# The first up linear in seven products, with weight sums made in SBUF by accumulating DMAs, and the down linear by chunk and then by block

## The edit

The matrix product of the up linear is cut in two along the tokens, along the 1,024 inputs, and along the outputs (up features, gate features), and done in seven products of half the size in each direction (Strassen's scheme in the form with chained sums) in place of eight. Two blocks of 128 features are a group; a product of a group is four chunks deep, two blocks wide and 256 tokens long, and takes one 128x1024 tile. 11 groups by 7 products are 77 tiles, where there were 44. The activations' sums and differences are made once. The weight sums grow in place in SBUF: product 1's tile is quarter 0, and after its split an accumulating DMA adds quarter 1 to the same place for product 5, then quarter 3 for product 6, then quarter 2 for product 4; likewise product 3's tile grows into product 7's. Products 2, 3, 7 and 4 go on in the bank of 1, 5, 6 and 7, once ScalarE has copied or VectorE has subtracted what is in it. Five split tiles are kept instead of three.

The activations `a` are now split after the up linear. The down linear takes 14 of its 22 chunks with all eight output blocks in eight banks, one 128x1024 tile to a chunk; then the other eight chunks block by block, the last three blocks by halves. The accumulating DMAs for the second block's sums start later.

```diff
+UP_GROUPS = FC // 2
+UP_KEPT = 5
+DOWN_WIDE = 14
+DOWN_FULL = 5
+DOWN_HALVED = (5, 6, 7)
+DOWN_AHEAD = 4
+def up_order():
+    order = [(1, 0), (1, 1), (1, 2), (2, 0), (2, 1), (2, 2), (5, 0), (5, 1), (3, 0), (6, 0), (3, 1), (7, 0), (6, 1), (4, 0),
+             (5, 2), (7, 1), (3, 2), (4, 1), (6, 2)]
+    for g in range(3, UP_GROUPS - 1):
+        order += [(1, g), (7, g - 1), (2, g), (5, g), (4, g - 1), (3, g), (6, g)]
+    g = UP_GROUPS - 1
+    return order + [(1, g), (7, g - 1), (5, g), (4, g - 1), (3, g), (6, g), (2, g), (7, g), (4, g)]
...
 # TensorE
+            def up_chunk(n, j):
+                product, g = UP_ORDER[n]
+                if j == 0:
+                    up_ready(n)
+                (hi, lo), (in_hi, in_lo), b = tile_of(W["up"] + n), up_inputs(product), up_bank(product, g)
+                for block in range(2):
+                    w, dst = slice((4 * block + j) * P, (4 * block + j + 1) * P), bank[b][:, block * HALF:(block + 1) * HALF]
+                    first = product in (1, 5, 6) and block == 0 and j == 0
+                    e.matmul(dst, hi[:, w], in_hi[:, j, :], start=first, stop=False, skip_group_check=True)
+                    e.matmul(dst, lo[:, w], in_hi[:, j, :], start=False, stop=False, skip_group_check=True)
+                    done = e.matmul(dst, hi[:, w], in_lo[:, j, :], start=False, stop=(j == KC // 2 - 1), skip_group_check=True)
+                if j == KC // 2 - 1:
+                    done.then_inc(s_used, 1)
...
+            down_chunk(0, 0, DOWN_AHEAD)
+            up_product(len(UP_ORDER) - 1)
+            down_chunk(0, DOWN_AHEAD, KC)
+            for k in range(1, DOWN_WIDE):
+                down_chunk(k, 0, KC)
...
 # ScalarE
+            def up_centre(g):
+                e.wait_ge(*s_gate_before.at(g + 1))
+                e.wait_ge(*s_gate_after.at(g + 1))
...
+                for i in range(2):
+                    f = 2 * g + i
+                    e.activation(normed[:, i, :], exact[:, i, :], ACT.Identity, scale=col("ffn_conv_w", 3 * f + 1),
+                                 bias=col("ffn_conv_b", f)).then_inc(s_up_centre, 1)
...
+            def up_step(n):
+                product, g = UP_ORDER[n]
+                e.wait_ge(s_used, W["up"] + n + 1)
+                src = in_two(bank[up_bank(product, g)][:, :])
+                if product == 1:
...
+                    e.activation(first_kept(g), src, ACT.Copy).then_inc(s_first.sem, 1)
+                elif product == 5:
...
+                    e.activation(in_two(fifth[:, g % 2, :]), src, ACT.Copy).then_inc(s_fifth.sem, 1)
+                if n < len(UP_ORDER) - 1:
+                    prepare(W["up"] + n + UP_KEPT + 1)
+                if n and UP_ORDER[n - 1][0] == 7:
+                    up_silu(UP_ORDER[n - 1][1])
+                if product == 7:
+                    up_centre(g)
...
 # VectorE
+            def up_step(n):
...
+                if product == 4:
+                    e.tensor_tensor(act, first_kept(g), src, ALU.subtract).then_inc(s_up_after.sem, 1)
+                if n and UP_ORDER[n - 1][0] == 7:
+                    up_conv(UP_ORDER[n - 1][1])
+                if product == 6:
...
+                    e.tensor_tensor(gate_before, src, first_kept(g), ALU.subtract).then_inc(s_less_first.sem, 1)
+                if product in (3, 6) and n == max(UP_AT[(3, g)], UP_AT[(6, g)]):
...
+                    e.tensor_tensor(gate_before, gate_before, third, ALU.add).then_inc(s_gate_before.sem, 1)
+                if product == 7:
+                    e.tensor_tensor(gate_after, src, first_kept(g), ALU.subtract).then_inc(s_less_seventh.sem, 1)
...
+                    e.tensor_tensor(gate_after, gate_after, in_two(fifth[:, g % 2, :]), ALU.add).then_inc(s_gate_after.sem, 1)
+                if n >= 2 and UP_ORDER[n - 2][0] == 7:
+                    act_before(UP_ORDER[n - 2][1])
+                if product == 4:
...
+                    e.tensor_tensor(act, act, normed[:, :, AFTER], ALU.mult).then_inc(s_act_after.sem, 1)
+                if n < len(UP_ORDER) - 1:
+                    low(W["up"] + n + UP_KEPT + 1)
...
+            act_before(UP_GROUPS - 1)
+            split = 1
+            for k in range(DOWN_WIDE):
+                while split < min(FC, 2 * k + 4):
+                    a_split_lo(split)
+                    split += 1
...
 # GpSimd's queue
+            def onto(n, place, there, quarter, g):
+                e.wait_ge(s_lo, W["up"] + n + 1)
+                e.dma_start(place, io["w_up4"][quarter, g, :, :], accum_op=ALU.add).then_inc(there.sem, 16)
+            for n, (product, g) in enumerate(UP_ORDER):
+                if product == 1:
+                    onto(n, chain_place(g % 3), s_chain_sum[g % 3], 1, g)
+                elif product == 5:
+                    onto(n, chain_place(g % 3), s_chain_sum[g % 3], 3, g)
+                elif product == 6:
+                    onto(n, chain_place(g % 3), s_chain_sum[g % 3], 2, g)
+                elif product == 3:
+                    onto(n, side_place(g % 2), s_side_sum[g % 2], 1, g)
...
-                    e.wait_ge(s_used, W["up"] + 20 + 2 * (PER_PRODUCT * n + i))
+                    e.wait_ge(s_used, W["down"] + 4 + 2 * (PER_PRODUCT * n + i))
```

More of the change, by code:

```diff
@@ L125, in block, with apart @@
             at += n
+    def apart(self, group, count):
+        self.first.setdefault(group, len(self.tile_load))
+        self.tile_load += [None] * count
+        self.where += [(0, 0, SLOT)] * count
     def wide(self, group, name, t):
@@ L151, in load_order @@
         l.block("full1", "w_out", o)
[L152 to L155, removed]
+    l.apart("up", len(UP_ORDER))
+    for k in range(DOWN_WIDE):
+        l.tile("down", io["w_down_wide"][k, :, :], D, k, 1)
+        if l.n_rows < 4 * KC and k >= 2:
             l.row()
     for o in range(KC):
-        l.block("down", "w_ffn_down", o)
+        l.tile("down", io["w_down_rest"][o, :, :], (FC - DOWN_WIDE) * P, DOWN_WIDE, FC - DOWN_WIDE)
     for o in range(2 * AC):
@@ L1137, in tensor_program @@
[L1137 to L1146, removed]
@@ L1147, in tensor_program, with up_ready @@
-            turn = (turn + KC - 1) % 6
-            def down_half(half):
-                b, tok = (turn + half) % 6, HALVES[half]
-                free(b)
[L1155 to L1165, removed]
+            def up_ready(n):
+                product, g = UP_ORDER[n]
+                if product == 1:
+                    if g < 3:
+                        free(up_bank(product, g))
+                    else:
+                        e.wait_ge(*s_act_before.at(g - 2))
+                elif product == 2:
+                    e.wait_ge(*s_first.at(g + 1))
+                elif product == 5:
+                    if g < 2:
+                        free(up_bank(product, g))
+                    else:
+                        e.wait_ge(*s_gate_before.at(g - 1))
+                elif product == 3:
+                    e.wait_ge(*s_fifth.at(g + 1))
+                elif product == 6:
+                    if g < 2:
+                        free(up_bank(product, g))
+                    else:
+                        e.wait_ge(*s_up_after.at(g - 1))
+                elif product == 7:
+                    e.wait_ge(*s_less_first.at(g + 1))
+                else:
+                    e.wait_ge(*s_less_seventh.at(g + 1))
+                if g == 0 and product > 2:
+                    n_parts = {5: KC // 2, 6: KC, 3: KC + 2, 7: KC + 4, 4: KC + 8}[product]
+                    e.wait_ge(*h_two.hi.at(KC + n_parts))
+                    e.wait_ge(*h_two.lo.at(KC + n_parts))
@@ new lines, in up_product @@
+            def up_product(n):
+                for j in range(KC // 2):
+                    up_chunk(n, j)
+            for j in range(KC // 2):
+                e.wait_ge(*h_two.hi.at(j + 1))
+                e.wait_ge(*h_two.lo.at(j + 1))
+                up_chunk(0, j)
+                up_chunk(1, j)
+                if j == 1:
+                    second_sum(1)
+            second_spread(1)
+            up_product(2)
+            e.wait_ge(*h_two.hi.at(KC))
+            e.wait_ge(*h_two.lo.at(KC))
@@ new lines, in tensor_program @@
+            for n in range(3, len(UP_ORDER) - 1):
+                up_product(n)
+            last = UP_GROUPS - 1
+            freed[up_bank(1, last - 2)], freed[up_bank(1, last - 1)], freed[up_bank(1, last)] = (
+                s_act_before.at(last - 1), s_act_before.at(last), s_act_before.at(last + 1))
+            freed[up_bank(6, last - 1)], freed[up_bank(6, last)] = s_up_after.at(last), s_up_after.at(last + 1)
+            freed[up_bank(5, last - 1)], freed[up_bank(5, last)] = s_gate_before.at(last), s_gate_before.at(last + 1)
@@ new lines, in down_product, with down_ready, down_chunk @@
+            def down_product(o, w, k, tile, first, last):
+                hi, lo = tile
+                dst, in_lo = in_two(bank[DOWN_BANK[o]][:, :]), in_two(a_lo[:, k, :])
```

(145 more changed lines are left out.)

416 lines of the change are left out of this document (321 added, 95 removed).

## What the kernel has to compute

```python
def _conv_ffn(h, w_up, conv_w, conv_b, w_down):
    gate, up = jnp.split(h @ w_up, 2, axis=-1)        # (512, 1024) @ (1024, 2 * 2816)
    gate = _dwconv(gate, conv_w, conv_b)              # 3 taps over the tokens
    return (jax.nn.silu(gate) * up) @ w_down          # (512, 2816) @ (2816, 1024)

        h2 = _modulate(_rmsnorm(x, norm2_g[l]), mod_l[3], mod_l[4])
        x = x + mod_l[5] * _conv_ffn(h2, ffn_w_up[l], ffn_conv_w[l], ffn_conv_b[l], ffn_w_down[l])
    return _rmsnorm(x, final_norm_g)
```

## The kernel as it stood

| | |
|---|---|
| median of 3 runs | 1345.2 us |
| span of the profiled execution | 1344.0 us |
| TensorE matmul busy | 1328.5 us (99%), 6,892 matmuls |
| TensorE weight load busy | 1105.3 us (82%) |
| VectorE busy | 826.2 us (61%) |
| ScalarE busy | 628.5 us (47%) |
| GpSimd busy | 54.6 us (4%) |
| DMA | 193.46 MB, mean 144 GB/s |
| up linear: its weight loads are issued | from 248.5 to 487.3 us |
| down linear: its weight loads are issued | from 491.5 to 610.8 us |

### Its profile

How to read it: one execution, slowest core, us unless ns; L and a number is a source line. 1 busy time by engine, 2 the same in 40 slices (tenths; PEclk the granted TensorE clock), 3 DMA queues, 4 the chain that set the end, 5 groups by cost and what they waited for, 6 DMA issues and landing times.

```text
span 1344.0 us, 17461 instructions
## 1 busy us (share of the span) xinstructions
PE 1328.5 (99%) x6892; PEld 1105.3 (82%) x6892; DVE 826.2 (61%) x1171; ACT 628.5 (47%) x911; POOL 54.6 (4%) x73
## 2 busy tenths in 40 slices
PE   9999999999999999999999999999999999999998
PEld 7787877888888888889988778788898888888886
DVE  5679875685554443334535544444877866666897
ACT  6646768453333333223424555333734333434764
POOL 0000000000001111111000000000000500000000
PEclk9999999999999999999999999999999999999999
DMA  9834412323357677776232212233604625333764
GB/s 375 312 124 149 147 49 86 136 95 141 141 188 190 176 191 178 197 187 170 90 110 66 76 63 71 71 95 116 197 17 168 263 94 141 110 97 115 220 205 139
DMA packets 55152, 193.46 MB, mean 144 GB/s; under 512 B 6368, under 2 KB 8672, under 8 KB 53664
## 3 DMA queue, kind: packets, MB, share of 16 engines
q1 hardware_dynamic: 46448, 156.04, 34.8%
q0 software_dynamic: 8624, 36.31, 10.8%
HBM read 184.46 MB, written 28.05 MB: 158 GB/s over the span
## 4 chain that ended last, share of the span: by engine, by line
PE 92%; DVE 4%; ACT 2%; issue 1%; DMA 0%; SPq 0%; DVEq 0%; ACTq 0%
PE banks L681 25%; PE banks L685 25%; PE banks L682 25%; PE banks L1438 3%; PE banks L1437 3%; PE banks L1436 3%; PE banks L1002 1%; PE banks L845 1%; PE banks L856 1%; PE banks L985 1%; PE banks L848 1%; PE banks L1257 1%; PE banks L1293 1%; DVE w_lo L2079 1%; PE banks L973 1%
## 5 line engine op out<-in xcount | busy, mean ns | idle before, releaser
L681 PE MATMUL banks<-h_hi,w_hi 128*128 128x512 f32 (+1 forms) x1248 | 469.7, 378 | 1.0 <-DVE w_lo L2079 0.5
L682 PE MATMUL banks<-h_hi,w_lo 128*128 128x512 f32 (+1 forms) x1248 | 465.2, 374 | 0.0
L685 PE MATMUL banks<-h_lo,w_hi 128*128 128x512 f32 (+1 forms) x1248 | 460.4, 375 | 0.8 <-DVE h_lo L2433 0.2
L2079 DVE TENSOR_TENSOR w_lo<-raw_w,w_hi 128x1024 fp32r<-128x1024 f32 (+2 forms) x215 | 252.4, 1180 | 238.5 <-ACT w_hi L1474 238.3
L1474 ACT ACTIVATE w_hi<-raw_w 128x1024 fp32r<-128x1024 f32 (+2 forms) x215 | 214.6, 1003 | 193.2 <-PE banks L685 168.7
L681 PEld LDWEIGHTS banks<-h_hi,w_hi 128*128 128x128 f32 x1248 | 234.8, 188 | 47.7 <-issue 6.1
L682 PEld LDWEIGHTS banks<-h_hi,w_lo 128*128 128x128 f32 x1248 | 235.0, 188 | 40.5
L685 PEld LDWEIGHTS banks<-h_lo,w_hi 128*128 128x128 f32 x1248 | 231.4, 188 | 44.9 <-DVE h_lo L2433 1.7
L681 PE MATMUL banks<-a_hi,w_hi 128*128 128x512 f32 (+1 forms) x198 | 72.5, 366 | 0.0
L682 PE MATMUL banks<-a_hi,w_lo 128*128 128x512 f32 (+1 forms) x198 | 72.3, 365 | 0.0
L685 PE MATMUL banks<-a_lo,w_hi 128*128 128x512 f32 (+1 forms) x198 | 72.3, 365 | 0.0
(11 more groups left out here) (353 smaller groups left out, 1911.6 us busy)
## 6 DMA issues: line engine op xcount, KB each, us to landing
raw_w<-in_w_ffn_up SPq DMA_DIRECT2D x44, 512.0 KB, 4.4
raw_w<-in_w_up SPq DMA_DIRECT2D x44, 512.0 KB, 4.0
down_sums<-in_w_down POOLq DMA_DIRECT2D x40, 512.0 KB, 5.3
raw_w<-down_sums SPq DMA_DIRECT2D x25, 512.0 KB, 4.2
raw_w<-in_ada_rows SPq DMA_DIRECT2D x24, 512.0 KB, 4.1
early<-in_ada_turned SPq DMA_DIRECT2D x8, 1024.0 KB, 17.9
raw_w<-in_w_gates SPq DMA_DIRECT2D x16, 512.0 KB, 3.2
raw_w<-in_w_ffn_down SPq DMA_DIRECT2D x16, 448.0 KB, 4.1
```

The lines of the kernel that those rows point to most:

```text
L681: e.matmul(dst, lhs_hi, rhs_hi, start=first, stop=False)
L682: e.matmul(dst, lhs_lo, rhs_hi, start=False, stop=False)
L685: return e.matmul(dst, lhs_hi, rhs_lo, start=False, stop=last)
L2079: e.tensor_tensor(lo[:, 0:n], raw[:, i % RAW, 0:n], hi[:, 0:n].bitcast(F32), ALU.subtract).then_inc(s_lo, 1)
```

## On the chip

The kernel now needs 1.0% more time.

The kernel became slower: 1358.8 us in the median of 4 runs (1356.2 to 1361.3) against 1345.2 us, a ratio of 1.0101 with a 95% interval of 1.0087 to 1.0115. The profiled execution has a span of 1357.0 us (1344.0 before). The forecast was 1325 us.

A forecast was written before the change was run, and what follows sets the result against it. It took TensorE to bound both linears of the first block. 1345.2 - 24.8 (matmuls saved) + 4 (handoff) - 0.5 (more hidden) = 1324, with 1 us allowed 1325 us; range 1318 to 1336 in 8 cases of 10.

The forecast's parts named there:

- The work saved: Up linear: 1,056 matmuls at 222 ns become 1,848 of 256 columns at 113.6 ns, removing 24.8 us from the path.
- The longer start: Longer start on the first half of the inputs: with the three halved outputs, hides about 0.5 us more than before.
- both engines' work fits: Up linear, per two features: VectorE's 16.4 us and ScalarE's about 11 us fit in 19.1 us, VectorE with little room.
- Four tiles stand ready as a cushion: Up linear's weight sums: three products (8.2 us) and four ready tiles cover transfers of 6.2 us median, 8.5 at most.
- an allowance of 1 us: Added to the summed time for smaller waits, taking 1324 to 1325 us.
- The forecast's way to a slower time: Accumulating into SBUF takes over 11 us: eleven pairs wait, 65 us more, near 1385 us; slower had chance 0.07.
- The handoff: Up to down linear: last pair's work precedes the second chunk's split; TensorE has 2.7 us left and waits 4 us.
- Three halved outputs: Three outputs done by halves: with the longer start on the inputs' first half, hide about 0.5 us more.

## Review

### Why the prediction was wrong

**The main cause.** Seven products do save TensorE time, 17.8 us by the forecast's own count of matmuls. More than that came back: TensorE's listed waits from 255 to 700 us are 26.5 us where they were 1.5, and half clock behind three of them costs 5.5 us more. The largest part has one cause. ScalarE and VectorE work through fixed lists; they stand still on weight sums that have not landed, and the copies and subtractions that TensorE needs from the banks stand behind them. Measured: with the 44 accumulating DMAs and their waits left out the kernel took 1345.0 us in place of 1358.8; with ScalarE's order at the start alone changed, all DMAs in place, 1349.4 us. The two overlap and do not add up. Another 5.8 us are lost at the start of the down linear by chunk and 4.2 us at the norm behind it, by the two traces.

**The work saved was put at 24.8 us, by 222 ns and 113.6 ns per matmul. It is 17.8 us.** The figures came from dividing a window by the number of matmuls in it, and that number includes those that reach over its edges; in a window of 5 us that is 5%. From start to start the spacing is 226.7 ns for 512 columns and 119.9 for 256: 1,056 x 226.7 - 1,848 x 119.9 ns = 17.8 us. (3 of the 44 blocks were in halves of 256 columns before the change too, which is 0.9 us; against the kernel as it was, 18.8 us are saved.) The kernel before with 41 up blocks in halves of 256 columns took 1358.2 us, 13.0 us more, as these figures say (12.9) and the forecast's do not (5.1). So a matmul has 107 ns per 256 columns and some 13 ns besides, and halving the columns doubles the 13 ns: of the eighth that the scheme saves (29.9 us) it gives 12.1 back. The Trainium skill, page "TensorE: Matmul & The Clock Gate", section "Back-to-back issue gap", gives the columns divided by 2.4 plus 2.5 ns as the gap of a single matmul, 109 and 216 ns; the traces here are 11 ns above it in both forms. By the page's two figures the term would have been 26 us, an estimate. The same section's sustained 131 ns for 512 columns is not what this kernel shows: it has 226.7.

**The longer start was to hide 0.5 us more. It cost 17.4 us.** From the first matmul of the up linear to the eleventh product 46.2 us pass for 10 products of 2.88 us. (The kernel before lost 3.8 us in its whole up linear.) 10.9 us are one wait for a copy of 0.57 us, 2.1 us the matmuls at half clock behind it. The forecast added up VectorE's and ScalarE's work per pair and found room (16.4 of 19.1 us), but never followed their order through the first groups. This step, that both engines' work fits, is the one that failed first. There ScalarE stood idle for 7.49 us, until 299.95 us, on the tile whose sum for product 6 had not landed. That sum could be issued only at 294.41 us, behind VectorE's remainder of the tile before it; the inputs of four products were still to be split, and the copy stood behind them all, at 310.53 us. With the copy and two of the splits moved ahead the wait fell from 10.9 to 0.3 us and the time by 9.4 us; of the 13 us that the stall and its half clock cost, 3.6 were not won, and later waits for VectorE and ScalarE grew. With no sums to wait for but the old order, 5.65 us of the wait stayed.

**"Four tiles stand ready as a cushion" against transfers of 6.2 us.** The transfers were as fast as assumed: 5.5 us in the median, 10.6 at most. The cushion holds for TensorE's tiles: TensorE's waits for a tile in the up linear come to 0.7 us. What the step left out is that the tile's split and the evacuation of the banks are in one list: ScalarE waited 54 us for these DMAs between 316 and 510 us, and while it waited it copied no bank, and VectorE's subtractions stood behind remainders that need ScalarE's high parts. From 319.2 us to the end of the up linear 7.1 us were lost, against an allowance of 1 us; 4.4 us of them are listed waits for VectorE and ScalarE, and 0.4 us of these remained without the sums. The forecast's way to a slower time was slow accumulating transfers, over 11 us each, for 65 us more (on 1325 us that is 1390, not 1385). The kernel did become slower, but not in that way: the slowest transfer took 10.6 us, and the loss came from what stands behind the tiles in the lists. The Trainium skill, page "Perfetto Trace Analysis", section "Tensor Engine Instruction", says of ScalarE and VectorE that they are strict first in, first out; the wait behind a late tile agrees, 7.49 us idle with a filled bank and ready inputs.

**The handoff was put at 4 us, for the split of the second chunk. It cost 5.8 us, and for another reason.** The wait itself was 3.96 us, close to the forecast partly by luck: the same work of the last pair comes before both, but what TensorE waited for was a bank: the down linear by chunk wants all eight banks at once, and the last pair holds one until its Silu is multiplied. With the second chunk split earlier the kernel took 1358.2 us, and with the eighth block of two chunks put off as well 1359.9 us: the wait then moved on to the fifth chunk, 5.3 us, since the loads stood for 15 us behind rows that VectorE had no time to reduce. The rest of the 5.8 us is mostly the half clock after the wait: the windows from 528 to 532 us have 0.50 and 0.71.

**Three halved outputs were to hide the norm better, by 0.5 us. The stage became 4.2 us longer.** In the trace of the changed kernel TensorE waits 0.91 us for a tile of q and k and 2.43 us for the last squares, then has a clock of 0.51 from 654 to 656 us. The last add of the residual came at 651.39 us, 5 us after its matmuls, behind the norm of the first half and two tiles in VectorE's list. No run changed this part: it is read from the trace, not isolated.

**The sum.** Relative to the forecast of 1325 us: 7.0 us less saved; 18.7 us more lost in the up linear (17.4 and 7.1 us, less the 4.8 us by which the kernel before exceeds 1,056 x 226.7 ns, less the 1 us allowed); 1.8 us at the handoff; 4.7 us at the norm (4.2 lost, 0.5 not won); and 1.1 us by which the up linear begins later. That is 33.3 us by the traces, and 1358.8 - 1325 is 33.8 us. With the start reordered, the eighth block late and the sums left out together, the kernel took 1341.1 us, 4.1 us faster than before. So even with no weight sum to wait for, more than three quarters of the 17.8 us saved are still spent, on 13.2 us of listed waits, 4.9 of them at the handoff, and on the half clock behind two of them. What a version with the sums in place and all orders mended would take was not tried.

### What to carry to other kernels

Before adding up an engine's work per period, write down its list around each transfer that it waits for, and see what other engines need from the entries behind; here a late tile was harmless for TensorE, which reads it, and costly through the next entries of the list, on which TensorE waited. Take a matmul's price from start to start, and count what fewer columns per matmul give back. Removing a wait is worth what the next limit allows: at the handoff 4.0 us went and 5.3 us came.

### What the runs showed of the hardware

- Halving the columns takes a matmul from 226.7 to 119.9 ns at the full clock. In such stretches the weight loads are busy for the whole window (20.00 of 20 us, against 16.57 with 512 columns). Which of the two, the loads or a fixed cost of the matmul, makes the 13 ns was not tested.
- Accumulating DMAs into SBUF took about twice the time of the 16 DMA engines for a byte. From 320 to 500 us of the changed kernel the software queue, which carries only these there, moved 17.66 MB in 59.5% of 180 us of 16 engines, 97 engine-us per MB; the hardware queue's plain loads moved 12.58 MB in 19.7%, 45 per MB. In the same stretch of the kernel before the accumulating DMAs into DRAM moved 10.49 MB in 27.3%, 75 per MB.
- The granted clock fell to half around the long waits of TensorE, and stayed there for some time after it went on. In the changed kernel the 10.91, 3.96 and 2.43 us waits were each followed by matmuls at half clock (23 of 256 columns at 213 ns after the longest), which cost about 2.1, 1.7 and 1.7 us. At the first two the clock fell before TensorE went on, at the third 0.9 us after. It does not follow from the length of the wait alone: with the second chunk split earlier, the clock stayed at half for longer after the same 3.96 us, to 534 us where it had been 531 (in windows of 2 us, 0.50 from 528 to 534), and did not fall at all after the same 2.43 us.
